# Two VectorE instructions for the first LayerNorm of an encoder kernel

### What does this kernel compute?

```python
def layer_norm(x, g, b):
    xf = x.astype(F32)
    mu = jnp.mean(xf, axis=-1, keepdims=True)
    var = jnp.mean(jnp.square(xf - mu), axis=-1, keepdims=True)
    y = (xf - mu) * lax.rsqrt(var + LN_EPS) * g.astype(F32) + b.astype(F32)
    return y.astype(x.dtype)

def run_trunk(x, meta_tokens, ln_in_g, ln_in_b, params):
    ...
    h = layer_norm(jnp.concatenate([meta, x], axis=1), ln_in_g, ln_in_b)
    for l in range(DEPTH):
        lp = {name: arr[l] for name, arr in params.items()}
        h = encoder_layer(h, lp, cos, sin)     # begins with h @ w_in
    return h[:, N_META:]
```

### Which lines change?

ScalarE's x * rstd - mean * rstd, VectorE's small product for -mean * rstd, VectorE's product with ln_g and GpSimd's sum with `bias` go. In their place VectorE makes (x - mean) * ln_g and then that times rstd plus `bias`, both 128x1024, at the place in its list where the product with ln_g stood. `normed`, on which the next load of `x_in` waits, is now signalled by the first of the two.

```diff
@@ gpsimd @@
-                def shift(t):
-                    if t == 0:
-                        pool.wait_ge(ln_loaded, 64)
-                    pool.wait_ge(gained, t + 1)
-                    pool.wait_ge(bias_made, t + 1)
-                    nc.gpsimd.tensor_tensor(hn[:, t % 2, :], hn[:, t % 2, :], bias[:, t % 2, :], ALU.add).then_inc(hn_done, 1)
...
-                    if is_tile(t + 1):
-                        shift(t + 1)
@@ scalar @@
-                def normalise(t):
-                    q = t % 2
-                    act.wait_ge(nmr_done, t + 1)
-                    wait(act, tp_done, 2 * (t - 1))
-                    if t - 2 >= OWN0:
-                        act.wait_ge(h_stored[q], 16)
-                    nc.scalar.activation(hn[:, q, :], x_in[:, q, :], ACT.Identity, bias=nmr[:, q, :], scale=rstd[:, q, :]).then_inc(normed, 1)
...
-                        normalise(t + 1)
                         make_bias(t + 1)
@@ vector @@
-                    wait(dve, normed, t - 1)
+                    wait(dve, hn_done, t - 1)
...
-                def centre(t):
-                    q = t % 2
-                    dve.wait_ge(rstd_done, t + 1)
-                    nc.vector.scalar_tensor_tensor(out=nmr[:, q, :], in0=mv[:, q, 0:1], scalar=-1.0, in1=rstd[:, q, :],
-                                                   op0=ALU.mult, op1=ALU.mult).then_inc(nmr_done, 1)
-
-                def scale(t):
+                def normalise(t):
                     q = t % 2
                     if t == 0:
                         dve.wait_ge(ln_loaded, 64)
+                    wait(dve, tp_done, 2 * (t - 1))
+                    if t - 2 >= OWN0:
+                        dve.wait_ge(h_stored[q], 16)
+                    nc.vector.scalar_tensor_tensor(out=hn[:, q, :], in0=x_in[:, q, :], scalar=mv[:, q, 0:1], in1=ln_g[:, :],
+                                                   op0=ALU.subtract, op1=ALU.mult).then_inc(normed, 1)
                     dve.wait_ge(normed, t + 1)
-                    nc.vector.tensor_tensor(hn[:, q, :], hn[:, q, :], ln_g[:, :], ALU.mult).then_inc(gained, 1)
+                    dve.wait_ge(rstd_done, t + 1)
+                    dve.wait_ge(bias_made, t + 1)
+                    nc.vector.scalar_tensor_tensor(out=hn[:, q, :], in0=hn[:, q, :], scalar=rstd[:, q, :], in1=bias[:, q, :],
+                                                   op0=ALU.mult, op1=ALU.add).then_inc(hn_done, 1)
...
                     if is_tile(t + 1):
-                        scale(t + 1)
+                        normalise(t + 1)
...
-                    if is_tile(t + 2):
-                        centre(t + 2)
```

More of the change, by code:

```diff
@@ L130, in front @@
         rstd = sb("fr_rstd", [P, 2, 1])
-        nmr = sb("fr_nmr", [P, 2, 1])
         w_in = sb("fr_w", [P, QKV])
@@ L158, in front @@
         rstd_done = sem("fr_rstd_done")
-        nmr_done = sem("fr_nmr_done")
         normed = sem("fr_normed")
-        gained = sem("fr_gained")
         hn_done = sem("fr_hn_done")
```

### What does the profiler show before the change?

One profiled execution on the slowest core, in us unless ns is written; L12 is line 12 of the kernel. 1 busy time (PEld: TensorE's weight loads), 2 busy tenths in 40 slices (PEclk: granted clock), 3 DMA queues, 4 the chain that ended last, 5 costly groups with the idle time before them and its releaser, 6 DMA issues. The chain is left out here.

```text
span 950.6 us, 20908 instructions; the slowest of 8 cores (935.1 to 950.6 us)
## 1 busy us (share of the span) xinstructions
PE 733.6 (77%) x8819; PEld 633.5 (67%) x8819; DVE 543.6 (57%) x1059; ACT 400.7 (42%) x815; POOL 287.8 (30%) x164
## 2 busy tenths in 40 slices
PE   0569257888898918997979788888248699999993
PEld 0558257788898915564657677777226699999992
DVE  5896322476655533785887999973076533333325
ACT  3553133432222115874774756553142344343420
POOL 2465433343311020101012121200071836556331
PEclk9899769998899967997995977777559799999997
DMA  7433161112321043103022222000296367465401
GB/s 209 131 111 107 43 160 56 48 48 73 120 63 35 26 121 113 32 26 91 5 65 69 59 58 58 14 15 25 78 312 230 108 220 244 138 211 188 159 19 45
DMA packets 84218, 93.43 MB, mean 98 GB/s; under 512 B 9784, under 2 KB 69755, under 8 KB 84125
## 3 DMA queue, kind: packets, MB, share of 16 engines
q1 hardware_dynamic: 84125, 92.09, 31.5%
HBM read 78.49 MB, written 13.58 MB: 97 GB/s over the span
## 5 line engine op out<-in xcount | busy, mean ns | idle before, releaser
L2192 POOL TENSOR_TENSOR ta_w_lo<-w_raw_in,ta_w_hi 128x2048 fp32r<-128x2048 f32 x22 | 103.7, 4738 | 71.5 <-ACT ta_w_hi L2238 71.5
L545 PE MATMUL fc_a<-h_hi,co_w_hi 128*128 128x390 f32 (+1 forms) x248 | 91.3, 368 | 31.0 <-POOL co_w_lo L265 11.1
L2447 PE MATMUL ta_A<-ta_x_hi,ta_w_hi 128*128 128x256 f32 x352 | 100.1, 284 | 1.4 <-DVE ta_x_lo L2345 1.4
L2447 PE MATMUL ta_A<-ta_x_lo,ta_w_hi 128*128 128x256 f32 x352 | 100.0, 284 | 0.0
L2447 PE MATMUL ta_A<-ta_x_hi,ta_w_lo 128*128 128x256 f32 x352 | 100.0, 284 | 0.0
L897 DVE SCALAR_TENSOR_TENSOR co_sh<-co_raw,co_mu_tile,co_sh 128x128 f32<-128x128 f32 (+2 forms) x152 | 67.1, 508 | 52.1 <-ACT co_sh L770 51.7
L545 PE MATMUL fc_a<-h_hi,co_w_lo 128*128 128x390 f32 (+1 forms) x248 | 89.1, 359 | 0.0
L545 PE MATMUL fc_a<-h_lo,co_w_hi 128*128 128x390 f32 (+1 forms) x248 | 88.9, 358 | 0.0
L768 ACT ACTIVATE co_raw<-fc_a 128x384 f32<-128x384 f32 (+1 forms) x31 | 14.8, 478 | 154.5 <-PE fc_a L545 131.5
L545 PEld LDWEIGHTS fc_a<-h_hi,co_w_hi 128*128 128x128 f32 x248 | 52.7, 212 | 32.0 <-issue 11.4
L2447 PEld LDWEIGHTS ta_A<-ta_x_hi,ta_w_hi 128*128 128x128 f32 x352 | 67.3, 191 | 2.7 <-DVE ta_x_lo L2345 1.8
(11 more groups left out here) (268 smaller groups left out, 1883.7 us busy)
## 6 DMA issues: line engine op xcount, KB each, us to landing
w_raw_in<-in_w_ffn_in SPq DMA_DIRECT2D x22, 1024.0 KB, 10.0
ta_raw_out<-in_w_ffn_out SPq DMA_DIRECT2D x11, 1024.0 KB, 5.2
co_w<-in_w_in SPq DMA_DIRECT2D x13, 512.0 KB, 5.1
sc_x<-scratch_chT SPq DMA_DIRECT2D x22, 256.0 KB
fr_x<-in_x SPq DMA_DIRECT2D x10, 512.0 KB, 3.7
w_raw_in<-in_w_out SPq DMA_DIRECT2D x4, 1024.0 KB, 16.2
sc_UV<-scratch_v SPq DMA_DIRECT2D x22, 128.0 KB, 3.0
scratch_chT<-co_sh SPq DMA_DIRECT2D x4, 576.0 KB, 3.1
```

Source lines behind the costliest of these rows:

```text
L545: last = nc.tensor.matmul(mm[:, group_bank(m, g), 0:cols.stop - cols.start], w[:, m % 2, k, :], x[:, k, cols], start=(j == 0), stop=(j == ...
L2192: nc.gpsimd.tensor_tensor(w_lo[:, i % 2, x, :], raw(i, x), w_hi[:, i % 2, x, :].bitcast(F32), ALU.subtract).then_inc(w_lo_done[x], 1)
L2447: last = nc.tensor.matmul(A[:, f % 4, x * OWN:(x + 1) * OWN], w[:, i % 2, x, (2 * k + q) * P:(2 * k + q + 1) * P], m[:, k, :], start=(j == ...
```

### What were the times without the change?

| | |
|---|---|
| time, median of 2 runs | 953.01 us (951.57 to 954.46) |
| profiled execution, its own time | 952.41 us |
| its span (slowest core, core 7) | 950.6 us |
| VectorE busy, 50 to 70 us | 19.28 of 20 us |
| TensorE busy, 50 to 70 us | 12.16 of 20 us |
| ScalarE busy, 50 to 70 us | 11.69 of 20 us |
| GpSimd busy, 50 to 70 us | 13.17 of 20 us |
| VectorE, TensorE busy, 90 to 110 us | 10.54, 8.90 of 20 us |
| DMA share, 50 to 70 us | 0.34 |

### Did it help?

The edit cost 0.63% of the run time.

The changed kernel takes 959.14 us (median of 12 runs), the kernel before 952.78 us (median of 11). The ratio is 1.0063 with a 95% interval from 1.0045 to 1.0081: slower by 4.3 to 7.7 us. The profiled execution took 958.84 us, its span on the slowest core (here core 1) is 957.0 us.

The account below looks back on a forecast made before the run. VectorE was taken to set the first stage's pace, then the x load loop at 7.2 us per tile: +5.7 us over some seven steps, about +1 at the start, about -1 near the stage's end; 958.5 us, range 952 to 966.

Parts of the forecast that it names:

- VectorE sets the pace, and its list grows from 6.39 to 6.85 us: Middle of first stage, per tile: VectorE loses 1.13, 0.07 and a 0.86 us stall, gains 2.52 us, giving 6.85 us.
- The loop over the load becomes the tighter one, 7.2 us: First stage: next x load waits for the first new instruction; 1.28 + 3.7 load + 2.22 to next normalisation, 7.2 us.
- Seven steps of 0.8 us, 5.7 us: First stage: each of some seven tile steps takes 0.8 us more, +5.7 us together, with a short new DMA wait.
- The start, +1 us: Start of the kernel: the second x load comes later and holds weight loads behind it in SyncE's list, about +1 us.
- the opposite case, a faster kernel: Start: GpSimd's sums also stall weight splits and loads land early enough; first products 2 to 3 us sooner, total 951 us.
- the other half of that case: Second condition for the faster 951 us total: the loads land early enough.
- The end, -1 us, because TensorE gets its tile without GpSimd's sum: Near the end of the first stage: TensorE need not wait for GpSimd's sum, about -1 us.
- the later work did only shift, as forecast: From about 83 us on: TensorE sets the order and all later work only shifts.

### Why the prediction came out as it did

The forecast was 958.5 us, 5.5 above the kernel before, within 952 to 966. The measured time is 959.14 us, and the ratio of 1.0063 stands for 6.0 us. The main cause is the one forecast: work was taken from two engines that had time and given to VectorE, which set the pace, and at the same time the load of x was tied to a later instruction. A tile of the first stage took 6.40 us before and 7.35 to 7.44 us after, over all cores; from tile 2 to tile 9 that is 5.2 to 6.1 us. Of the five steps of the forecast the first holds in all its terms, the second in kind but 0.2 us short, the third in its sum only, and the two at the edges of the stage miss.

**VectorE sets the pace, and its list grows from 6.39 to 6.85 us: right.** With a third buffer for x, which takes the wait for the load away and leaves the work, a tile took 6.87 us. The terms held too: the new instructions measured 1.28 us each (forecast 1.276, from the like ones of the last stage), and the 128x128 product with the gain went from 1.15 to 0.29 us.

That stall looks like a lock between two engines in the trace of before: the product ended at 59.02 us, 0.15 us behind the end of GpSimd's 2.35 us sum, while the 128x512 subtractions from PSUM next to it overlapped the same sum, which began at 56.52 us, and still took 1.28 us for two, as after.

```profile
56.36 1.28 DVE L400 TENSOR_TENSOR h_lo<-fc_a,h_hi 128x512 fp32r<-128x512 f32 x2
```

The Trainium skill, in "SBUF — State Buffer", section "SBUF: two separate sides", says that a VectorE instruction with two inputs in SBUF and a GpSimd instruction that reads SBUF exclude each other for the whole instruction. This trace agrees: 1.15 us with the sum beside it, 0.29 without.

**The loop over the load becomes the tighter one, 7.2 us: right in kind, 0.2 us short.** It measured 7.40 us in the trace: 1.31 us to the issue, 3.86 from issue to the start of the statistics, 2.23 to the next normalisation. The load was counted with a median of 3.7 us, so 0.16 of the 0.2 us lie there. That the release alone does it was shown in the kernel before: with its loads tied to the product with ln_g, and nothing else changed, a tile took 7.21 us. The two costs are not a sum but the longer of two loops.

**Seven steps of 0.8 us, 5.7 us: right in the sum, 5.2 and 6.1 us in two profiles, and in part by luck.** The steps were not alike: from tile 2 to tile 9 the median step grew by 0.5, 0.6, 0.9, 1.0, 1.0, 1.2 and 0.2 us in the first of the two. The full loop cost more than 0.8 us a tile, and it held for four of the seven.

**The start, +1 us: not seen, +0.2 and +0.4 us with a spread of 5 us between the cores.** The load of tile 2 was issued later as forecast (14.23 in place of 8.94 us), but the first weight split, which had run beside GpSimd's sum, took 0.95 in place of 2.61 us, and all eight splits together 7.6 us in place of 10.8 and 11.3 (medians of two profiles). The forecast had kept this gain for the opposite case, a faster kernel; the other half of that case, loads that land early enough, did not come, as the statistics waited 0.43 us for x. That the two cancel is argued here; no run takes them apart.

**The end, -1 us, because TensorE gets its tile without GpSimd's sum: wrong, +1.8 and +1.0 us.** TensorE was not waiting for that sum. In the kernel before, on core 7, the sum of tile 8 ended at 78.09 us, and TensorE began to transpose that tile at 80.52 us, just behind its matmuls of tile 7. What it did wait for is VectorE's product with the gain: on all 64 cores of the eight profiles of all kernels the product of tile 7 began 0.1 us behind the end of that one, in the kernel before at 78.34 us (core 7), in the changed one at 82.33 us (core 1).

```profile
75.70 2.39 POOL L260 TENSOR_TENSOR fr_hn<-fr_hn,fr_bias 128x1024 f32<-128x1024 f32 x1 [1.12 <-DVE fr_hn L391]
77.05 1.19 DVE L430 TENSOR_TENSOR fr_qk<-fr_qk,fr_gain 128x128 f32<-128x128 f32 x1
...
81.93 0.29 DVE L411 TENSOR_TENSOR fr_qk<-fr_qk,fr_gain 128x128 f32<-128x128 f32 x1
```

The first two lines are the kernel before, the last is the changed one. The stretch behind got longer by TensorE's clock: where the product of tile 7 began at a granted clock of 1.00 it took 18.4 us before and 18.6 us after, only 0.2 us more, so that there the later work did only shift, as forecast. But TensorE ran at least part of the start of that product at the lower clock on 11 of 16 cores after the change and on 6 of 16 before. On core 1 the first six pairs of matmuls and the transposes took 5.54 us at a granted clock of 0.50, where they took 2.97 us at full clock before. Whether the change brought the lower clock, two profiles of each kernel don't show.

The misses do not cancel: by the forecast's terms the stage ends 5.7 us later, and it ended 6.8 and 6.9 us later. That the time came within 0.6 us of the forecast is in part luck; the interval of the measured loss, 4.3 to 7.7 us, holds 5.7 as well as 6.9.

### What carries over to other kernels?

Before moving work to the engine that sets the pace, add up its list for one tile, with the stalls that other engines cause it: here 2.52 us of new work cost only 0.47 us, since an instruction of 1.13 us, a small one and a stall of 0.86 us went. Then look at what the moved instruction releases: the last reader of a load buffer signals the next load, and moving that reader by 2 to 3 us made a hidden load of 3.8 us visible, at up to 0.8 us per tile. A buffer more takes that wait away; it does not pay for the added work.

### What did the runs show of the hardware?

In all eight profiles the stretch behind the loop had about three lengths, 18.4 to 18.6, 19.8 to 20.8 and 21.1 to 21.5 us, and they go with TensorE's granted clock of 1.00, 0.72 to 0.77 and 0.50 to 0.54 over the six us from the start of the first long product. How long TensorE had waited just ahead of it doesn't decide the clock alone: in one profile of the changed kernel a core began at 1.00 after 3.46 us and another at 0.50 after 3.49 us. With twelve matmuls, whose results nothing read, in each of three waits ahead of it, 5 of 8 cores began at full clock, where 5 of 16 did without them; so few cores don't show that the matmuls did it, and no gain showed in the time.

GpSimd's one-column power took 1.52 us where it began beside the first new instruction of VectorE (48 times in two profiles) and 0.55 us in the other 112 cases, so the lock works in both directions; here nobody waited for it.
